# Layout in DRAM of the first pieces of x and of the weights, and the engine that issues the vectors' transfer

### Which function is being tuned?

```python
def reference(x, ...):                      # x: (1, 512, 1024) float32
    for layer in range(2):
        h = rms_norm(x, norm_mix_pre[layer])
        if layer == 0:
            y = shortconv_gla_mixer(h, ...) # z = h @ w_in; width-3 conv mixer | gated linear attention; @ w_out
        else:
            y = conformer_conv(h, ...)      # pointwise + GLU, causal depthwise conv width 31, LayerNorm, silu, pointwise
        x = x + rms_norm(y, norm_mix_post[layer])
        h = rms_norm(x, norm_mlp_pre[layer])
        y = jnp.square(jax.nn.relu(h @ mlp_w1[layer])) @ mlp_w2[layer]   # 1024 -> 4096 -> 1024
        x = x + rms_norm(y, norm_mlp_post[layer])
    return x
```

### What was edited?

The weights and x are laid out in DRAM by the host before the launch. The halves of chunks 0 and 1 become contiguous blocks of 512 KB each (before, each partition's 4 KB of a half stood 8 KB from the next partition's), and so do the four pieces of `x_t` (before, each partition's 4 KB stood 16 KB from the next). What is written in SBUF is the same. The transfer of `vec` is issued by ScalarE as its first instruction instead of by SyncE as its first.

```diff
-            sp.dma_start(vec[:, :], vecs).then_inc(s_vec, 16)
             def first_half(i, j):
-                at = slice(j * CHUNK // 2, (j + 1) * CHUNK // 2)
-                sp.dma_start(raw[i][:, at], stream[i][:, at]).then_inc((s_raw_first[i], s_raw[i])[j], 16)
+                block = stream[i][j * P // 2:(j + 1) * P // 2, :].rearrange("p (h n) -> (p h) n", h=2)
+                sp.dma_start(raw[i][:, j * CHUNK // 2:(j + 1) * CHUNK // 2], block).then_inc((s_raw_first[i], s_raw[i])[j], 16)
 
             def load_xt(j):
-                sp.dma_start(xt[:, 2 * j:2 * j + 2, :, :], x_t[:, 2 * j:2 * j + 2, :, :]).then_inc(s_xt[j], 16)
+                sp.dma_start(xt[:, 2 * j:2 * j + 2, :, :], x_t[j]).then_inc(s_xt[j], 16)
...
+            act.dma_start(vec[:, :], vecs).then_inc(s_vec, 16)
             act.wait_ge(s_zeroed, 1)
             nc.scalar.activation(r_idle[:, 0:1], one[:, :], ACT.Sqrt)
             act.wait_ge(s_vec, 16)
...
-    return np.stack([c.reshape(P, CHUNK) for c in chunks])
+    chunks = [c.reshape(P, CHUNK) for c in chunks]
+    chunks[:PIECED] = [c.reshape(P, 2, CHUNK // 2).transpose(1, 0, 2).reshape(P, CHUNK) for c in chunks[:PIECED]]
+    return np.stack(chunks)
...
-               "x_t": np.ascontiguousarray(rows.reshape(TILES, P, KT, P).transpose(3, 2, 0, 1)),
+               "x_t": np.ascontiguousarray(rows.reshape(TILES, P, KT // 2, 2, P).transpose(2, 4, 3, 0, 1)),
```

### What does the profiler show before the change?

One profiled execution on the slowest core, in us unless ns is written; L12 is line 12 of the kernel. 1 busy time (PEld: TensorE's weight loads), 2 busy tenths in 40 slices (PEclk: granted clock), 3 DMA queues, 4 the chain that ended last, 5 costly groups with the idle time before them and its releaser, 6 DMA issues.

```text
span 375.4 us, 8007 instructions; the slowest of 8 cores (348.5 to 375.4 us)
## 1 busy us (share of the span) xinstructions
PE 363.1 (97%) x3542; PEld 239.1 (64%) x3542; DVE 120.9 (32%) x236; ACT 116.8 (31%) x287; POOL 5.0 (1%) x17
## 2 busy tenths in 40 slices
PE   6899999999999899999999999999999999999996
PEld 6668453588975673333235555579999876666664
DVE  0792552366601032001001000057967623221002
ACT  2773672523452022030030000055768442100000
POOL 1010000000000000000000000000000000000000
PEclk9999999999999988888888888888888999999999
DMA  7999999999999999999999999997776899999401
GB/s 145 283 344 309 340 346 347 335 349 346 325 319 282 351 341 340 347 344 343 347 346 281 340 340 340 347 343 268 251 257 248 257 298 304 331 339 350 155 2 29
DMA packets 18083, 111.78 MB, mean 298 GB/s; under 512 B 3072, under 2 KB 3328, under 8 KB 5504
## 3 DMA queue, kind: packets, MB, share of 16 engines
q1 hardware_dynamic: 18048, 111.26, 89.3%
HBM read 110.99 MB, written 0.26 MB: 296 GB/s over the span
## 4 chain that ended last, share of the span: by engine, by line
PE 93%; DMA 2%; ACT 2%; DVE 1%; issue 0%; SPq 0%; DVEq 0%
PE ps L1153 40%; PE ps L1146 17%; PE ps L1394 9%; PE ps L1321 3%; DMA raw<-stream 2%; PE ps L1294 2%; PE ps L1434 2%; PE ps L1296 2%; PE ps L1295 2%; PE ps L1171 2%; PE ps L1180 2%; PE ps L1181 1%; PE ps L1182 1%; PE ps L1216 1%; PE ps L1135 1%; PE ps L1415 1%
## 5 line engine op out<-in xcount | busy, mean ns | idle before, releaser
L1153 PE MATMUL ps<-raw,h_quad 128*32 128x512 f32 x336 | 45.2, 700 | 0.0
L1153 PE MATMUL ps<-raw,mid 128*32 128x256 f32 x672 | 44.5, 437 | 0.0
L1153 PEld LDWEIGHTS ps<-raw,mid 128*32 128x32 f32 x672 | 24.2, 124 | 20.3 <-issue 1.0
L1153 PEld LDWEIGHTS ps<-raw,h_quad 128*32 128x32 f32 x336 | 13.6, 123 | 27.7 <-issue 27.7
L1153 PE MATMUL ps<-raw,h_win 128*32 128x512 f32 (+1 forms) x288 | 26.4, 522 | 0.0
L1146 PE MATMUL ps<-raw,mid_own 128*64 128x256 f32 x240 | 26.3, 379 | 0.0
L1146 PE MATMUL ps<-raw,h_own 128*64 128x256 f32 x224 | 26.0, 382 | 0.2 <-ACT h_own L679 0.2
L1146 PEld LDWEIGHTS ps<-raw,mid_own 128*64 128x64 f32 x240 | 17.2, 137 | 8.7 <-issue 0.2
L977 DVE COPY mid<-ps 128x512 f32<-128x512 f32 x6 | 4.1, 691 | 54.4 <-PE ps L1415 54.4
L1146 PEld LDWEIGHTS ps<-raw,h_own 128*64 128x64 f32 x224 | 16.0, 137 | 7.7 <-issue 1.3
L651 ACT ACTIVATE end_junk<-y 128x256 f32<-128x256 f32 x4 | 1.7, 417 | 59.8 <-DVE y L926 59.8
(11 more groups left out here) (234 smaller groups left out, 523.5 us busy)
## 6 DMA issues: line engine op xcount, KB each, us to landing
raw<-stream SPq DMA_DIRECT2D x87, 1024.0 KB, 17.4
raw_hi<-stream SPq DMA_DIRECT2D x11, 1024.0 KB, 17.7
xt<-x_t SPq DMA_DIRECT2D x4, 512.0 KB, 10.6
raw<-stream SPq DMA_DIRECT2D x4, 512.0 KB, 11.1
xk<-x_tok SPq DMA_DIRECT2D x3, 512.0 KB, 22.2
sq_const<-squares SPq DMA_DIRECT2D x1, 512.0 KB, 20.3
xw<-x_tok SPq DMA_DIRECT2D x1, 512.0 KB, 24.1
mask_in<-masks SPq DMA_DIRECT2D x1, 288.0 KB, 20.8
```

The source lines that it names most:

```text
L1153: last = nc.tensor.matmul(ps[quad * QUAD:(quad + 1) * QUAD, bank, 0:n], of[:, r_at * QUAD:(r_at + 1) * QUAD], w[:, w0 + quad * n:w0 + (qua ...
```

### What were the times without the change?

| what | before |
|---|---|
| time, median of 3 | 377.57 us (377.21 to 390.21) |
| the profiled execution's own time | 377.21 us |
| its span on the slowest core (core 2) | 375.4 us |
| spans of the cores | 348.5 and 349.9 us (cores 0, 1), 374.4 to 375.4 us (cores 2 to 7) |
| granted TensorE clock, mean | 1.00 (cores 0, 1), 0.918 to 0.920 (cores 2 to 7) |
| PE busy, core 2 | 363.1 us (97%) |
| read from DRAM, core 2 | 110.99 MB, 296 GB/s over the span |

### Did it help?

New time over old: 1.0052, so slower.

| what | before | after |
|---|---|---|
| time, median of 14 runs each | 377.47 us | 379.96 us |
| ratio to before | | 1.0052, 95% interval 1.0032 to 1.0073 |
| the profiled execution's own time | 377.21 us | 379.46 us |
| its span on the slowest core | 375.4 us (core 2) | 377.6 us (core 3) |

The ratio leaves disturbed runs out. The kernel became slower by 0.5%, a small loss but one that its interval keeps clear of 1.

What follows compares the result with a forecast made beforehand. The prediction took the first transfers to bound the kernel where the change acts. Faster contiguous reads plus 0.2 us from moving the vectors summed to 1.8 to 2.8 us saved, giving 375.2 us, range 372.0 to 378.0 us.

Steps and rivals of the forecast that it cites:

- The step that moving the vectors' transfer to ScalarE frees 0.38 us of issue on SyncE and, though it then shares the DMA engines, gains 0.2 us: At the start: 0.38 us of issue ahead of x's first piece is freed; 0.2 us counted because the engines are shared.
- The rival that the vectors land later and hold up ScalarE's first product by 2 us or more, with no faster reads behind it, for about 379 us: At the start: late vectors, interleaved with x and weights, delay ScalarE by 2 us or more; about 379 us, no own chance.
- The step that contiguous blocks bring the first weights, and with them the first product, 1.6 to 2.6 us sooner: First half of chunk 0: faster contiguous reads bring the first product forward by half to four fifths of 3.2 us.
- The bound of 3.2 us: Before the first product: 512 KB that took 4.7 us would take as little as 1.5 us, saving up to 3.2 us.
- The rate of 346 GB/s that I took from the next stretch: First transfers: contiguous blocks read at up to the next stretch's 346 GB/s, instead of 151 GB/s.
- The step that what the start gains reaches the end nearly whole: Behind the start: TensorE is nearly always busy, so the 1.8 to 2.8 us gained should reach the end nearly whole.

### Why was the prediction wrong?

**The main cause.** Issuing the vectors' transfer from ScalarE put it on a second queue beside SyncE's, in flight together with pieces of 512 KB, and it landed at 5.3 to 10.6 us (mean 7.0) instead of 3.1 to 3.6 us (mean 3.3). TensorE's 40 warming products multiply the vectors, take 6.1 to 7.5 us and stand ahead of the first real product, which therefore started at 14.09 us on the slowest core instead of 11.58 us. With this move alone, in the old layout, the kernel took 380.72 us beside 377.69 us; with the layout alone it took 377.30 us. With the whole change the time went from 377.47 to 379.96 us, about as much as the first real product came later on the slowest core (2.5 us).

**The step that moving the vectors' transfer to ScalarE frees 0.38 us of issue on SyncE and, though it then shares the DMA engines, gains 0.2 us.** This step failed, in its sign and by an order of size. The earlier issue was real: the first piece of x was issued at 0.74 us instead of 1.17 us. Sharing was counted as a cost to the others and not to the vectors. Issued first by SyncE, with the other pieces 0.43 us and more behind on the same queue, they landed 2.3 to 2.8 us after their issue. Issued by ScalarE at the same moment as SyncE's first piece of 512 KB, they took 4.5 to 9.8 us. With SyncE held back until the vectors had landed, they took 2.3 to 2.5 us from ScalarE too, so the sharing is the reason and not the issuing engine. The Trainium skill (DMA: Bandwidth & Descriptors, "Issuing engines are not separate DMA queues") says of the DMA engines that transfers of several issuing engines run on the same 16 engines and interleave, and what issuing from several saves is sequencer time. The Trainium skill (DMA: Bandwidth & Descriptors, "Queues, rings and completion order") has each DMA engine go round the queues that have work. The landings on the slowest core agree with both: 2.4 us from issue alone, 6.7 us when shared.

**The rival that the vectors land later and hold up ScalarE's first product by 2 us or more, with no faster reads behind it, for about 379 us.** The event was named, and the time nearly met, but with the wrong waiter and outside the range of 372.0 to 378.0 us that was given. That the time is close is in part luck, as the reads did become faster. ScalarE's first product was hardly held up: it started at 7.0 us in the mean of the cores against 6.7 us before, when it waited for x. It is not what paid either: ScalarE's first weights, the next thing it needs, came at 8.95 us on the slowest core, and the low part was ready at 10.3 us. The waiter was TensorE's warming. The trace before had it in plain sight: 40 products from 3.59 to 9.92 us, waiting for the vectors, with only 1.66 us between their end and the first real product. On that core any landing later by more than 1.66 us had to move the start. When the warming was made to multiply zeros instead, with the vectors about as late (5.5 to 7.9 us), the first products started at 9.2 to 10.9 us and the kernel took 377.80 us.

**The step that contiguous blocks bring the first weights, and with them the first product, 1.6 to 2.6 us sooner.** The direction was right, the size was off. The bound of 3.2 us behind it left out the warming: with the vectors landing as before it ends at 9.92 us, so on the slowest core no reads, however fast, could bring the first product more than 1.66 us forward. The bound also gave the 4.7 us between the first piece of x and the first weights to 512 KB alone, while the 151 GB/s of that stretch moved about 0.7 MB in them, which at 346 GB/s would take about 2.1 us and not 1.5, an estimate from these rows. Between 5 and 10 us the transfers moved a mean of 266 GB/s with the whole change, and 273 with the layout alone, against 207 before and 195 with the move alone. The first weights were ready for ScalarE 0.6 to 0.7 us sooner in the mean of the cores (9.06 us against 9.66, and 8.99 against 9.67). The rate of 346 GB/s that I took from the next stretch was not reached in this one. And even this gain was cut: with the layout alone the warming, ending at 10.2 to 11.3 us, stood in front of the first product on half of the cores. Over all runs of the layout alone the cores near 0.92 of the clock had a mean span of 374.1 us against 375.0 us; on the time of the slowest core a gain stays open (0.9976, interval 0.9947 to 1.0005).

**The step that what the start gains reaches the end nearly whole.** Right, and so it does for a loss, as long as the clock holds. Over the six profiled kernels a core with a mean clock of 0.917 to 0.921 had 363.2 to 364.0 us behind its first product, wherever that stood between 9.2 and 15.2 us, save two cores of the kernel with the move alone at 361.9 and 362.0, whose lower value no run explains. Two cores whose clock fell to half behind the warming, with means of 0.915 and 0.916, had 365.4 and 365.3 us.

What stays open: whether the vectors are quick from SyncE because they stand first on the one queue or because they go out 0.43 us ahead of the rest, as no run gave them such a start on ScalarE's queue; whether the warming is worth its 6 to 7 us, as no run left it out; and why on single cores the first weights came late even in contiguous blocks (10.83 us on one core against 7.73 us on another of the same run). No run took that last one apart.

### What carries over to other kernels?

Before moving a small transfer that many wait for to another queue, list all its waiters, also those that compute nothing needed: a warming block on TensorE is work in series, and its start is set by whatever it reads. Issued first on the one queue, the vectors landed about as fast as with nothing else in flight (2.3 to 2.8 us against 2.3 to 2.5 us from issue); issued at the same moment on a second queue beside large transfers, they landed 3.7 us later in the mean, to save 0.4 us of issue. And a warming block should not wait for a transfer: with zeros in place of the vectors the first real product came 3.6 us sooner in the mean. It then ended up to 2.9 us ahead of the real work, and behind the longest of these gaps the clock fell; a warming long enough to close that gap may avoid this, which no run here tried.

### What did the runs show of the hardware?

- A transfer of 183.5 KB landed 2.3 to 2.5 us after its issue when alone, and 4.5 to 9.8 us after it (6.7 us on the slowest core) beside 512 KB transfers of another queue. The spread between the cores of one run, 5.3 us, is larger than the mean delay of 3.7 us.
- With the first pieces read as 128 rows of 4 KB that lie 8 and 16 KB apart, a core moved 195 to 207 GB/s in the mean between 5 and 10 us (single cores 149 to 273); with the same rows as contiguous blocks it moved 266 to 273 (single cores 248 to 298), with the DMA engines about equally busy (0.79 to 1.00 against 0.87 to 1.04).
- TensorE's granted clock fell to 0.50 for about 3 us after an idle gap of 2.88 us behind 6.67 us of warming on zeros, and, with SyncE held back, after a gap of 2.3 us behind 6.08 us of warming. On other cores of the same two runs gaps of 2.8 and 2.4 us left it at 1.00. A core where it fell had 1.5 to 1.7 us more behind its first product than the mean of the other cores near 0.92 of its run.
